# A two-block transformer step on eight cores: the order of the prologue, its bias tiles and its small inputs

**Profile.** How to read it: one execution, slowest core, us unless ns; L and a number is a source line. 1 busy time by engine, 2 the same in 40 slices (tenths; PEclk the granted TensorE clock), 3 DMA queues, 4 the chain that set the end, 5 groups by cost and what they waited for, 6 DMA issues and landing times.

```text
span 770.0 us, 9388 instructions; the slowest of 8 cores (764.5 to 770.0 us)
## 1 busy us (share of the span) xinstructions
PE 697.6 (91%) x3820; PEld 426.2 (55%) x3820; DVE 345.3 (45%) x651; ACT 233.0 (30%) x416; POOL 189.0 (25%) x93
## 2 busy tenths in 40 slices
PE   1677888999999999999998899999999999999974
PEld 0235567777887465575755465555566666543321
DVE  5689954532786658964234314011402018720000
ACT  0644242232325666662102332011110116611000
POOL 4642610202027995300223222022220000000000
PEclk9998999999999999999999999999999999999999
DMA  7999342222240351109924768768796599999994
GB/s 171 320 305 288 113 122 84 55 81 83 66 134 20 110 151 43 28 1 267 326 77 132 200 220 251 254 196 285 228 316 232 188 304 322 348 319 341 342 328 157
DMA packets 53588, 150.31 MB, mean 195 GB/s; under 512 B 4609, under 2 KB 6305, under 8 KB 53546
## 3 DMA queue, kind: packets, MB, share of 16 engines
q1 hardware_dynamic: 46168, 137.00, 57.1%
q10 hardware_dynamic: 7378, 12.71, 5.1%
HBM read 144.98 MB, written 4.46 MB: 194 GB/s over the span
## 4 chain that ended last, share of the span: by engine, by line
PE 70%; issue 12%; DVE 10%; ACT 4%; DMA 2%; SPq 1%; ACTq 1%; POOL 0%; POOLq 0%; DVEq 0%
PE psum L772 31%; PE psum L1080 10%; PE psum L979 3%; DVE steps L1974 2%; DMA sq_scr<-in_k_tri 2%; PE psum L1283 2%; PE psum L1023 2%; PE psum L971 2%; PE psum L837 2%; PE psum L955 2%; PE psum L946 1%; PE psum L1263 1%; PE psum L954 1%; DVE AM L2181 1%; PE psum L1310 1%
## 5 line engine op out<-in xcount | busy, mean ns | idle before, releaser
L679 POOL TENSOR_TENSOR rstd<-stat,neg_half 128x1 f32<-128x1 f32 (+5 forms) x17 | 29.1, 1714 | 380.8 <-DVE stat L2072 225.4
L772 PE MATMUL psum<-w_hi,h_hi 128*128 128x512 f32 (+1 forms) x256 | 102.8, 401 | 0.0
L772 PE MATMUL psum<-w_lo,h_hi 128*128 128x512 f32 (+1 forms) x256 | 99.3, 388 | 0.0
L772 PE MATMUL psum<-w_hi,h_lo 128*128 128x512 f32 (+1 forms) x256 | 99.2, 388 | 0.0
L668 POOL TENSOR_TENSOR w_lo<-raw,w_hi 128x2048 fp32r<-128x2048 f32 x11 | 50.2, 4565 | 131.2 <-DVE w_hi L1903 131.2
L772 PEld LDWEIGHTS psum<-w_hi,h_hi 128*128 128x128 f32 x256 | 48.0, 188 | 18.6 <-issue 8.9
L693 POOL TENSOR_SCALAR steps<-keys,thr 128x512 bf16<-128x512 f32 x23 | 47.6, 2081 | 41.6 <-PE psum L837 34.4
L1974 DVE TENSOR_SCALAR steps<-keys,thr 128x512 bf16<-128x512 f32 x105 | 53.7, 582 | 0.8 <-PE psum L837 0.8
L772 PEld LDWEIGHTS psum<-w_hi,h_lo 128*128 128x128 f32 x256 | 48.1, 188 | 9.9 <-issue 1.0
L772 PEld LDWEIGHTS psum<-w_lo,h_hi 128*128 128x128 f32 x256 | 48.0, 188 | 9.8
L1887 DVE TENSOR_TENSOR w_lo<-raw,w_hi 128x2048 fp32r<-128x2048 f32 (+1 forms) x12 | 26.9, 2245 | 57.0 <-ACT w_hi L1489 56.8
(11 more groups left out here) (469 smaller groups left out, 1260.0 us busy)
## 6 DMA issues: line engine op xcount, KB each, us to landing
raw<-in_w_in SPq DMA_DIRECT2D x43, 1024.0 KB, 9.3
raw<-in_ada_w SPq DMA_DIRECT2D x9, 1024.0 KB, 8.8
raw<-in_w_out SPq DMA_DIRECT2D x7, 1024.0 KB, 7.8
slot_pe<-in_w_in SPq DMA_DIRECT2D x7, 1024.0 KB, 10.4
bias_scratch<-bias_out ACTq DMA_DIRECT2D x16, 256.0 KB, 5.4
raw<-in_w_sc_proj SPq DMA_DIRECT2D x4, 1024.0 KB, 9.8
bias<-bias_scratch ACTq DMA_DIRECT2D x12, 256.0 KB, 3.1
slot_h_end<-in_w_in SPq DMA_DIRECT2D x3, 1024.0 KB, 10.4
```

Source lines behind the costliest of these rows:

```text
L679: pool.tensor_tensor(rstd[:, a:a + n], stat[:, a:a + n], neg_half[:, 0:n], ALU.pow).then_inc(s("rstd_ready"), 1)
L772: last = pe.matmul(out, lhs, rhs, start=(i == 0 and k == 0 and a == 0), stop=(i == c["halves"] - 1 and k == HK - 1 and a == 2))
```

**Timings so far.**

| what | value |
|---|---|
| time, median of 3 runs | 776.86 us (774.34 to 796.06) |
| the profiled execution's own time | 771.8 us |
| its span, slowest core (core 7) | 770.0 us (cores 764.5 to 770.0) |
| busy: PE, DVE, ACT, POOL | 697.6, 345.3, 233.0, 189.0 us |
| granted TensorE clock, mean of core 7 | 0.986 |
| DMA, mean over the span | 195 GB/s, 150.31 MB |
| chain of waits, by engine | PE 70%, issue 12%, DVE 10%, ACT 4%, DMA 2% |

**Reference program.**

```python
mod = silu(c) @ ada_w + ada_b                  # 1024 -> 3 x 1024: shift, scale, gate
h = rms_norm(x, norm_g) * (1 + scale) + shift
proj = h @ w_in                                # dq, dk, dv, cq, ckv, kr, g
bias = rel_bias[t5_bucket(k_pos - q_pos)]      # 4 heads x 512 x 512
...                                            # cos, sin of the positions, lambda from diff_lambda
logit_d = where(allowed, dq @ dk * scale + bias, -1e30)
...                                            # differential and latent attention, gate, w_out
...                                            # second layer: mLSTM, short convolution, stick breaking, MLP
```

**Patch.** The small inputs come in three arrays (`places`, `early`, and `cols` with the identity in it) instead of 16 loads; `cols` and x are sent for from ScalarE's queue, x in four tiles. The pieces of `ada_w` are taken in the order of `ADA_ORDER`, so that shift and scale of the first 512 features come first, and the first half tile of the latent weights is fetched after two of them; the pieces no longer use the split buffers. Five bias tiles stand ahead of the latent product, six in its second half, five in q. GpSimd makes one step in eight (before: one in four for the first seven bias tiles, then one in eight); the ring holds 24 steps, the bias output ring 4 tiles instead of 8. The modulation matmuls write 32 rows from a padded `c_pad`. ScalarE scales x, in place of VectorE. Angles and lambda are worked out later.

```diff
-STEP_RING = 2 * BIAS_GROUPS
-N_BIAS, EARLY_BIAS = SEQ // 32, 7
-BIAS_RING = 8
+STEP_RING = 3 * BIAS_GROUPS
+N_BIAS, EARLY_BIAS, MID_BIAS = SEQ // 32, 5, 11
+BIAS_RING = 4
+ADA_ORDER = (0, 1, 4, 5, 2, 3, 6, 7, 8, 9, 10, 11)
...
-    fills = ([("ada", a) for a in range(N_SS)] + [("half", h) for h in range(b_end)]
+    fills = ([("ada", 0), ("ada", 1), ("half", 0)] + [("ada", a) for a in range(2, N_SS)]
+             + [("half", h) for h in range(1, b_end)]
...
-        if RAW <= n < N_SS:
-            slot = (*W_HI, *W_LO)[n - RAW]
...
-        return st % 8 == 7 or (st % 8 == 3 and st < BIAS_GROUPS * EARLY_BIAS)
+        return st % 8 == 5
...
+        load(places[:, :], A["places"], inputs_loaded)
+        load(begin[:, :], A["early"], inputs_loaded)
...
-                last = pe.matmul(bank[MOD_BANKS[a // 2]][32 * k:32 * k + 1, :], c_act[:, HK * (a % 2) + k:HK * (a % 2) + k + 1],
+                last = pe.matmul(bank[MOD_BANKS[a // 2]][32 * k:32 * k + 32, :], c_pad[:, HK * (a % 2) + k, :], w[:, k, :],
...
# TensorE, ahead of the latent product
-        bias_products(0)
-        modulation(0)
-        bias_products(1)
-        modulation(1)
-        modulation(2)
-        bias_products(2)
...
-        h1_tiles(4, KT)
-        bias_products(6)
-        pe.wait_ge(s("mod_read"), 2)
+        modulation(0)
+        bias_products(0)
+        modulation(1)
+        bias_products(1)
+        modulation_columns(0)
+        bias_products(2)
+        modulation(2)
+        pe.wait_ge(s("xn1_ready"), 4)
+        h1_tiles(0, 4)
+        bias_products(3)
+        modulation(3)
+        bias_products(4)
+        modulation_columns(1)
+        pe.wait_ge(s("mod_read"), 1)
...
# TensorE, ahead of bank j of half i of the latent product
         def beside_latents(i, j):
             if (i, j) == (0, 1):
+                h1_tiles(4, 6)
+                for a in (4, 5):
+                    pe.wait_ge(s("h1_lo"), 1)
+                    modulation(a)
+            elif (i, j) == (0, 2):
+                for a in (6, 7):
+                    pe.wait_ge(s("h1_lo"), 2)
+                    modulation(a)
+                modulation_columns(2)
                 pe.wait_ge(s("bias_evacuated"), EARLY_BIAS)
...
+            elif (i, j) == (0, 3):
+                modulation_columns(3)
+                h1_tiles(6, 7)
+            elif (i, j) == (1, 0):
+                h1_tiles(7, KT)
+            elif i == 1:
+                for m in (2 * j + 3, 2 * j + 4):
+                    bias_products(m)
+
+        def beside_queries(i, j):
...
+            if 0 < 4 * i + j <= N_BIAS - MID_BIAS:
+                bias_products(MID_BIAS - 1 + 4 * i + j)
+            if (i, j) == (1, 3):
+                latent_transposes()
...
# ScalarE
+        act.dma_start(cols[:, :], A["cols"]).then_inc(inputs_loaded, 16)
+        for t in range(TT):
+            act.dma_start(X[:, t, :], A["x"][t * P:(t + 1) * P, :]).then_inc(s(f"tile_loaded{t}"), 16)
...
+        modulation_rows(0)
         bias_rows(1)
         bias_rows(2)
+        act.wait_ge(s("rstd_ready"), 1)
+        for t in range(TT):
+            act.activation(X[:, t, :], X[:, t, :], ACT.Copy, scale=rstd[:, t:t + 1]).then_inc(s("xn1_ready"), 1)
+        weights_hi(0)
+        bias_rows(3)
         modulation_rows(1)
...
# VectorE
         dve_steps(0, 16)
+        dve.wait_ge(s("sq_in"), 4)
...
+        dve_steps(16, 24)
+        rsqrt()
+        dve_steps(24, 40)
...
+        lo_upto(1)
+        modulation_of(0)
+        for f in range(HK):
+            feature_rows_lo(f)
+        dve_steps(40, 64)
+        lo_upto(2)
+        modulation_of(1)
+        for f in range(HK, KT):
+            feature_rows_lo(f)
+        dve_steps(64, 88)
+        lo_upto(3)
+        dve_steps(88, 104)
+        lo_upto(4)
```

More of the change, by code:

```diff
@@ L68 @@
 N_COLS = _at
+EARLY_COLS = (("tri", P), ("lam", 256), ("level", 4 * 32), ("freq", 32), ("place", 4), ("rel_bias", 4))
+EARLY, N_EARLY = {}, 0
+for _name, _n in EARLY_COLS:
+    EARLY[_name] = N_EARLY
+    N_EARLY += _n
 STEPS = [(-(1 << 22), 15), (-90, 14), (-63, 13), (-45, 12), (-31, 11), (-22, 10), (-15, 9), (-11, 8),
@@ L93, in shape_constants @@
     return {
-        "k_ident": ident, "k_tri": neg_tri, "k_level": level.reshape(32, 4 * N_STEPS),
-        "k_place": place, "k_four": four.astype(np.float32),
-        "k_freq": inv_freq.reshape(1, 32), "k_fold": fold.astype(np.float32),
+        "ident": ident, "tri": neg_tri, "level": level.reshape(32, 4 * N_STEPS), "place": place,
+        "four": four.astype(np.float32), "freq": inv_freq.reshape(1, 32), "fold": fold.astype(np.float32),
     }
@@ L235, in build @@
     w_lo = [at(f"w_lo{i}", [P, HK, CH], F32R) for i in range(SPLIT)]
-    cols = at("cols", [P, N_COLS])
-    ident = at("ident", [P, P])
+    cols = at("cols", [P, N_COLS + P + 8])
+    ident, four = cols[:, N_COLS:N_COLS + P], cols[0:4, N_COLS + P:]
     tri = at("tri", [P, P], F32R)
@@ L247, in build @@
     sub_cols = at("sub_cols", [P, 1])
-    four = at("four", [4, 8])
     rstd_x = at("rstd_x", [P, TT])
     c_act = at("c_act", [P, 8])
+    lam = at("lam", [P, 4])
     q_gain = at("q_gain", [P, 3])
@@ L279, in build @@
     r = Region(pro)
-    keys_i = r("keys_i", [P, SEQ], I32)
-    lev, relb = r("lev", [32, 4 * N_STEPS]), r("relb", [32, 4])
-    place, d4 = r("place", [P, 4]), r("d4", [P, 4])
+    places = r("places", [P, SEQ + P + TT], I32)
+    keys_i, thr_i, pos_i = places[:, 0:SEQ], places[:, SEQ:SEQ + P], places[:, SEQ + P:]
+    begin = r("early", [P, N_EARLY])
+    tri_in, lam_row, lev, freq, place, relb = (begin[:, EARLY[n]:EARLY[n] + w] for n, w in EARLY_COLS)
+    d4 = r("d4", [P, 4])
     wb, wb_part = r("wb", [P, 2, 32]), r("wb_part", [P, 3, 2, 32], BF16)
-    thr_i, lim_i = r("thr_i", [P, P], I32), r("lim_i", [P, P], I32)
+    lim_i = r("lim_i", [P, P], I32)
     thr, lim = r("thr", [P, P]), r("lim", [P, P])
@@ L638, in _ @@
             sp.dma_start(dst, src).then_inc(slot_loaded[slot], 16)
[L639 to L645, removed]
         sp.wait_ge(s("out_ready"), 1)
@@ L697, in _ @@
         rsqrt(4)
-        pool_steps(24, 128)
+        pool_steps(24, 104)
         rsqrt(8)
+        pool_steps(104, 128)
         rsqrt(32)
@@ L799, in _ @@
         pe.wait_ge(inputs_loaded, 16 * N_IN)
-        pe.matmul(bank[3][:, 0:4], lev[:, :], relb[:, :], start=True, stop=True).then_inc(s("d4_done"), 1)
+        pe.matmul(bank[3][:, 0:4], lev[0:32, :], relb[0:32, :], start=True, stop=True).then_inc(s("d4_done"), 1)
         def modulation(a):
@@ L822, in modulation_columns @@
             pe.wait_ge(s("mod_row"), i + 1)
-            for f in range(4 * i, 4 * i + 4):
+            f0 = 4 * (ADA_ORDER[2 * i] // 2)
+            for f in range(f0, f0 + 4):
                 last = pe.matmul(bank[MOD_COLS_BANK[i]][:, f:f + 1], mod_row[:, f * P:(f + 1) * P], ones[:, 0:1],
@@ L828, in bias_products @@
         def bias_products(m):
-            if m >= 2:
+            if m > MID_BIAS:
+                pe.wait_ge(s("bias_evacuated"), m)
+            elif m >= 2:
                 pe.wait_ge(s("bias_evacuated"), m - 1)
@@ new lines, in _, with bias_rows @@
+        act.wait_ge(s("pool_set"), 3)
+        act.activation(c_pad[:, :, 0:1].rearrange("p k o -> p (k o)"), c_act[:, :], ACT.Copy).then_inc(s("c_ready"), 1)
+        def bias_rows(m):
+            act.wait_ge(s("step_used"), m + 1)
+            if m >= BIAS_RING:
+                act.wait_ge(s(f"bias_stored{m % BIAS_RING}"), 16 * (m // BIAS_RING))
+            act.activation(bias_out[:, m % BIAS_RING, :], bias_bank(m)[:, :], ACT.Copy, scale=-1.0).then_inc(s("bias_evacuated"), 1)
+            act.wait_ge(s("bias_evacuated"), m + 1)
+            act.dma_start(bias_d[m], bias_out[:, m % BIAS_RING, :]).then_inc(s(f"bias_stored{m % BIAS_RING}"), 16)
@@ L1522, in _, with modulation_rows @@
+        def modulation_rows(i):
+            act.wait_ge(ada_done, 2 * i + 2)
+            c0 = CH * (ADA_ORDER[2 * i] // 2)
+            act.activation(mod_row[:, c0:c0 + CH], bank[MOD_BANKS[i]][:, :], ACT.Copy).then_inc(s("mod_row"), 1)
         for t in range(TT):
+            if t == TT - 1:
+                bias_rows(0)
+            act.wait_ge(s(f"tile_loaded{t}"), 16)
             act.activation(sq_scr[:, :], X[:, t, :], ACT.Square, accum_out=stat[:, t:t + 1]).then_inc(s("sq_in"), 1)
             act.wait_ge(s("sq_in"), t + 1)
[L1526 to L1533, removed]
@@ L1569, in _ @@
         act.dma_start(wuv[:, :], A["w_uv"]).then_inc(late_loaded, 16)
-        for m in range(EARLY_BIAS, N_BIAS):
+        weights_hi(2)
+        for m in range(EARLY_BIAS, MID_BIAS):
             bias_rows(m)
[L1572 to L1583, removed]
         def products_out(t, side):
@@ L1597, in load_bias @@
             act.dma_start(bias_of(i), bias_d.rearrange("m (g r) k -> (m g) r k", r=16)[32 * t:32 * t + 32, 4 * h:4 * h + 4, :]
-                          ).then_inc(s(f"bias_loaded{i % 4}"), 16)
```

(104 more changed lines are left out.)

176 lines of the change are left out of this document (47 added, 129 removed).

**Outcome.** Run time stayed within half a per cent, down by 0.46%.

The changed kernel takes 0.9954 of the time of the kernel before, with a 95% interval of 0.9935 to 0.9973: about 3.6 us of 776, where 15 were forecast. Medians of all six runs are 781.42 us (772.04 to 820.19) for 776.92 (774.34 to 796.06); they hold executions in which some cores ran at a lower clock, and the ratio leaves these out. The profiled execution took 772.27 us, its slowest core (core 2) 770.1; in the profiled execution of the kernel before, taken apart from these runs, the slowest core took 770.0, so the gain is read from the ratio and not from these two.

The account below looks back on a forecast made before the run. The prediction took TensorE as what ends last over most of the span, idle roughly 45 us before q. It summed 107 - 84 - 7 - 1 = 15 us, so 760 us from about 775, 8 times in 10 between 752 and 769.

Parts of the forecast that it names:

- the input product need not wait for all of the modulation: Before the input product: only four of eight modulation pieces, the activations and half a weight tile are needed; about 8 MB.
- The product at 42 us: Start of the latent input product: forecast at 42 us instead of 66.92, after about 8 MB land near 30 us.
- its end near 84: End of the latent input product, where q begins: forecast near 84 us with six bias tiles in it, against 107.13.
- The second half near 62 us: Input product's second half of features: near 62 us, after 21 VectorE steps (about 11 us) and two queued modulation pieces.
- Five bias tiles, 7.4 us, and about 1 us of waits: In q: five moved bias tiles of 1.48 us, 7.4 in all, stay on TensorE's path, plus about 1 us waits.
- about 4 us more, partly hidden: VectorE's list: 112 steps instead of 105, claimed to add about 4 us, partly hidden.
- Nearly all of it reaches the end: Stages after q: they wait for TensorE, so nearly all of the 15 us gain was expected at the kernel's end.
- The other side: VectorE's queue and five-slot weight ring stall second half and q: 784 us; slower by over 2% was given 0.04.

**Why the prediction was wrong.**

The forecast was 760 us from 775: q begins 23 us sooner (84 for 107), 7 go back for the bias tiles that move into q, 1 for waits, and nearly all of the rest reaches the end, 15 us. The kernel gained about 3.6. On core 7, with 2.3 us gained at the end, q begins 19.3 us sooner, 14.9 are lost in q (to the first product of the normed latents, in k) and 2.1 behind it. Of the 12.7 us that are missing there, 6.9 are q's, 3.7 are q's later beginning, and 2.1 are a cost for which the sum had no term.

- **That the input product need not wait for all of the modulation: right.** It begins at 48.2 us for 66.9 on the same core, and q's first product comes at 87.9 for 107.1.
- **"The product at 42 us", "its end near 84": 6 and 4 us too early.** Two things that the forecast did not name hold the start. The first modulation piece lands near 17.6 us, 16 after it is sent for, beside x; with x sent for only behind it, it had landed by 10.9, but x then came late and the product began later still, at 50.9. And ScalarE's list puts two copies of bias tiles ahead of work on x: with these behind it, the product began 7 us sooner, at 39.1 us for 46.1 on the same core. But q began only 1 us sooner, since the second half's modulation rows stand in ScalarE's list behind a weight split whose weights come near 52 to 53 us in either order; TensorE waited 3.4 us for these rows and ran behind the wait at the lower clock.
- **"The second half near 62 us", 20 behind the start, because of 21 VectorE steps of about 11 us: near in size (21.1 us, 48.2 to 69.3), but by luck.** The steps took 8.4 us, 0.40 each, and TensorE waited 0.6 us in all that stretch: its own banks, transposes and modulation pieces fill it.
- **"Five bias tiles, 7.4 us, and about 1 us of waits" in q: the step that failed.** There is one wait of 7.0 us, at the 14th bias tile, where the kernel before waits 2.1 us in this stretch, and, at the lower clock level behind it, that tile takes 2.75 us instead of 1.48. Of the tile's eight steps seven stand in VectorE's list behind the squares for the norms of the latents, and one in GpSimd's behind the power that ends these norms. The latents are there at 89.9 us, but VectorE comes to their squares only at 96.0, behind bias steps and weight splits. The forecast put VectorE's longer list at "about 4 us more, partly hidden" and never walked the two lists through q, where the moved tiles meet the latent norms. From the first product of q to the first product of the normed latents the kernel now takes 45.8 us for 30.9.
- **The main cause of so small a gain is this wait.** With VectorE's last 21 steps reduced to one column each and moved, with GpSimd's steps, ahead of the norms, the wait was gone, the first product of the normed latents came 8.4 us sooner on core 7, and the kernel took 761.4 us, 0.9867 of the kernel before (0.9819 to 0.9914), for 0.9954 with the wait. That run leaves real work out, so it is what the wait costs and no version to use. Moving only GpSimd's one step for the tile left 4.35 us of the wait, to the end of VectorE's last step for it. A version that does all the work and puts the squares ahead of the steps was not run.
- **"Nearly all of it reaches the end": right in the main, but a cost came that the forecast had not looked for.** Without the wait some 6.7 us of the 8.4 reached the end, give or take 4. Behind the first transpose for the attention core 7 takes the same 533 us in both kernels. Ahead of it, 2.1 us are lost with no wait: a small new tile moved every array behind it by 32 bytes, and each 512-wide input matmul then starts every 233 ns instead of 227. The kernel before with only 32 bytes added shows the same 101.15 us in that stretch instead of 99.01; the changed kernel moved on to 512 bytes shows 99.01 again, and takes 0.9935 of the kernel before (0.9921 to 0.9949), which can't be told from the change's own 0.9954 (0.9935 to 0.9973).
- **The other side** (VectorE's longer list and the weight ring stall the second half and q, and give back the start and 8 us more) was right that VectorE's list stalls q, and too high in price: one wait of 7.0 us. The second half and the weight ring stalled nothing; TensorE's other waits up to the normed latents are 0.6 and 0.9 us.
- **That GpSimd makes fewer steps shows no gain and no loss.** With the larger share put back the squares began at the same 96 us, because VectorE's steps take 0.64 us beside two GpSimd steps in eight, 0.54 beside one; the ratio was 0.9972 (0.9957 to 0.9987).

Open: the loss in q on core 7 is 14.9 us. The bias tiles (8.3, the slow one among them), the wait beyond the 2.1 us of the kernel before (4.9) and the longer matmuls (0.8) make 14.0; the rest was not taken apart.

**What to carry to other kernels.**

When work is moved from an idle stretch into a busy one, walk the in-order list of every engine that feeds it, up to the place where it is now needed: a step behind an unrelated wait is late however early the consumer starts. An earlier start is worth only what the next input allows, here modulation rows that stand behind a split of weights still to come. A change that adds or merges small buffers also moves the large ones: compare the duration of an untouched matmul before reading anything else into a difference.

**What the runs showed of the hardware.**

- The place of the arrays behind the residual in SBUF, the split features among them, changes the step of float32 matmuls of 512 columns whose loads and operands are otherwise the same: 227 ns unmoved and 512 bytes on, 233 ns at 32 and 64 bytes on, in all eight cores, over 100 us in which TensorE waits for nothing. Weight loads keep their 188 ns. By the kernel's own layout the operand that streams (`w_hi`, `w_lo`) lies ahead of the residual and did not move; the one loaded as weights (the features) did. Which array and which unit between 64 and 512 bytes count was not tried. The page "SBUF — State Buffer" of the Trainium skill, section "Operand start alignment", asks only for a multiple of the element size and says that this is "about legality, not speed"; these runs give a speed.
- VectorE's step of 128 x 512 takes 0.40 us with GpSimd idle, 0.54 us where GpSimd makes one step in eight, and 0.64 us where it makes two; GpSimd's own step takes 1.54 us where VectorE makes none and 2.2 us beside VectorE's.
- In a wait of 7.0 us the granted TensorE clock fell from 1.00 to 0.50, and 24 matmuls behind it took 2.75 us for 1.48.
